# Products of a matrix of ones in TensorE's waits, in a two-layer float32 trunk

## The chip, the cores and the metric

The kernel runs on one core of one Trainium2 chip. The metric is the device time of one execution in microseconds (us), given as the median of several runs. PE is TensorE (its weight loads are listed apart as PEld), DVE is VectorE, ACT is ScalarE, POOL is GpSimd, and SP is the engine that issues most of the transfers.

## The reference

A trunk of two layers over 512 tokens of width 1024, in float32. Each layer adds a branch to the residual stream h; a final RMSNorm closes the trunk.

```python
def reference(x, ln_g, hg_w_in, hg_lb_logits, hg_norm_g, hg_w_out, att_w_in, att_w_out, rel_bias, final_g):
    h = x
    for i in range(DEPTH):                      # DEPTH = 2
        u = rmsnorm(h, ln_g[i])
        y = hgrn2_mixer(u, ...) if i == 0 else dilated_attention_mixer(u, ...)
        h = h + y
    return rmsnorm(h, final_g)
```

Layer 0 is a gated linear recurrence in chunks of 32 tokens, with 16 heads of 128; its in-projection is 1024 by 8192. Layer 1 is attention in three dilation groups with 16 heads of 128; its in-projection is 1024 by 20480. Both have an out-projection of 2048 by 1024. No branch can start before `rmsnorm(h)` is there, and the norm of layer 1 needs the whole output of layer 0.

## The kernel before, in words

**Layout.** h is held transposed in `hT` (128 partitions, 8 column tiles `k`, 512 tokens). The normalized input is `u`, again 8 tiles of 128x512. To multiply float32 data in a faster format, every operand is split into a high part and a remainder, `u_hi` and `u_lo`, `w_hi` and `w_lo`, and each product is three multiplications (`split_matmuls`, L428 to L434; the multiplication itself is L432).

**Engines.** Each engine has its own instruction stream, written out by hand, and they meet through semaphores. SP loads weight tiles (128x1024) into four slots of `raw`; ACT writes `w_hi` (L748, and L770 for the first four), DVE writes `w_lo` (L1036, and L1041 for the first four) and signals `w_ready`. PE accumulates in three banks `proj` and five banks `inner`. PE executes in program order: a wait in its stream holds back all that stands behind it.

**The opening, layer 0.** POOL sets the 128x128 matrix `ones` (L398). PE waits for it (L545), and then for the identity matrix (`const_loaded[0]`, L546) and for x, and transposes x in 32 steps (L554); DVE copies the transposes to `hT` (L1075). Meanwhile ACT squares x (L777) as its four tiles arrive and computes the reciprocal root of the mean square (L780, L782). PE transposes the parameters (L558). DVE then makes a diagonal matrix from the reciprocal roots, `y_f` (L1070), between the seventh and the eighth copy. PE multiplies `ones` by it (L561), which spreads the values over all partitions; ACT copies the result into `rstd` (L785). DVE copies the parameters (L1078, `param_ready`), makes the first `w_lo` (L1041) and then, for each of the 8 tiles, `tmp` (L1051), ACT makes `u_hi` from it (L759) and DVE `u_lo` (L1056, `u_ready`).

**The first values.** `first_values` (L470 to L489) is the first projection of each layer. It goes over the 8 tiles of u; for each it waits for the weights and for `u_ready`, and does 4 token blocks of 3 multiplications, into the three `proj` banks and `inner[0]`. In layer 0 three small products (`bias_rows`, L496) stand in its middle.

**Between the layers.** The last out-projection of layer 0 adds to `hT` (L1221). For each finished column tile ACT squares it (L766) and PE sums the squares over partitions by a multiplication with `ones` (`sum_squares`, L538 to L542, the multiplication is L541). The last two of these stand behind the out-projection (L638, L639). Then ACT computes `rstd` (L894, L896), and DVE and ACT make u of layer 1 as before (L1051, L759, L1056). PE goes on with `first_values(AT, KT)` (L640).

**After that** PE runs heads and value groups in a fixed order, with the small multiplications of the recurrence or of the attention (L576 to L610, L655 to L699) between the tiles of the projection. The final transposes are L526.

Of the kernel before, what the change touches and what calls it, by code (L numbers as in the profile page):

```python
# [36 lines left out]
P = 128  # L37
# [88 lines left out]
def program(nc, x, ln_g, hg_w_in, hg_lb, hg_norm, hg_w_out, at_w_in, at_w_out, rel_bias, final_g,  # L126
            consts, onehot, relmask, out):
    ctx = ExitStack()
    with ctx:
        def sb(name, shape, dt=F32):  # L130
            return ctx.enter_context(nc.sbuf_tensor(name, shape, dt))
# [18 lines left out]
        ones = sb("ones", [P, P])  # L150
# [63 lines left out]
        proj = [ctx.enter_context(nc.psum_tensor(f"proj{i}", [P, S], F32)) for i in range(BANKS)]  # L214
        inner = [ctx.enter_context(nc.psum_tensor(f"inner{i}", [P, S], F32)) for i in range(5)]
# [64 lines left out]
        def wait_emptied(eng, layer, q, e):  # L280

            _, bank, before = layer.event(q, e)
            eng.wait_ge(bank_free[bank], before + 1)
# [16 lines left out]
        def value_bank(layer, q, e):  # L300

            first = 0 if q is None else layer.heads
            if (layer is AT or q is None) and e == first + ST - 1:
                return inner[0]
            return proj[layer.event(q, e)[1]]
# [119 lines left out]
        def _(pe):  # L427
            def split_matmuls(bank, stationary, moving, first, last):  # L428

                ins = None  # L430
                for n, (a, b) in enumerate((("hi", "hi"), ("hi", "lo"), ("lo", "hi"))):
                    ins = nc.tensor.matmul(bank[:, :], stationary(a), moving(b),  # L432
                                           start=(first and n == 0), stop=(last and n == 2))
                return ins  # L434
# [35 lines left out]
            def first_values(layer, u_before):  # L470

                for k in range(KT):
                    if layer is HG and k == KT // 2:
                        bias_rows()
                    number, slot, _ = layer.tile(None, k // 2)
                    if k % 2 == 0:
                        pe.wait_ge(w_ready, number + 1)
                    pe.wait_ge(u_ready, u_before + k + 1)
                    for s in range(ST):
                        _, bank, before = layer.event(None, s)  # L480
                        if k == 0 and layer is AT and s < BANKS:

                            pe.wait_ge(bank_free[bank], before)
                        ins = split_matmuls(value_bank(layer, None, s), lambda a: u[a][:, k, s * P:(s + 1) * P],
                                            lambda b: w[b][:, slot, (k % 2) * S:(k % 2 + 1) * S], k == 0, k == KT - 1)
                        if k == KT - 1:
                            ins.then_inc(proj_done, 1)
                        elif k % 2 and s == ST - 1:
                            ins.then_inc(value_tile_done, 1)  # L489

            def bias_rows():

                pe.wait_ge(const_loaded[5], 16)
                pe.wait_ge(const_loaded[7], 16)
                for g in range(GROUPS):
                    nc.tensor.matmul(inner[1 + g][0:H, 0:EXT], relb_sb[:, g * H:(g + 1) * H],  # L496
                                     onehot_sb[:, g * EXT:(g + 1) * EXT], start=True, stop=True).then_inc(ext_done, 1)
# [40 lines left out]
            def sum_squares(k):  # L538

                pe.wait_ge(sq_ready, k + 1)  # L540
                nc.tensor.matmul(p_ss[:, :], ones[:, :], tmp[:, k % 2, :],  # L541
                                 start=(k == 0), stop=(k == KT - 1)).then_inc(ss_done, 1)  # L542


            pe.wait_ge(ones_ready, 1)  # L545
            pe.wait_ge(const_loaded[0], 16)  # L546
            for i in range(ST * KT):
                t, k = i // KT, i % KT
# [12 lines left out]
            nc.tensor.matmul(p_ss[:, :], ones[:, :], y_f[:, :], start=True, stop=True).then_inc(rstd_spread, 1)  # L561


            pe.wait_ge(param_ready, 1)
            first_values(HG, 0)
            pe.wait_ge(ones_r_ready, 1)
# [70 lines left out]

            sum_squares(KT - 2)  # L638
            sum_squares(KT - 1)  # L639
            first_values(AT, KT)  # L640
            for g in range(1, GROUPS):
                for s in range(ST):
# [97 lines left out]
        def _(act):  # L740
# [9 lines left out]
            def copy_values(layer, q, group, e):  # L750
                _, bank, _ = layer.event(q, e)
                number = layer.event(q, e)[0]
                act.wait_ge(proj_done, number + 1)
                nc.scalar.activation(v_sb[group][:, (e - (0 if q is None else layer.heads)) % ST, :],  # L754
                                     value_bank(layer, q, e)[:, :], ACT.Copy).then_inc(bank_free[bank], 1)
# [273 lines left out]
        def _(dve):  # L1029
# [91 lines left out]
            def gate(layer, q, h, g, event):  # L1121

                _, bank, _ = layer.event(q, event)
                dve.wait_ge(sigma_ready, g + 1)
                nc.vector.tensor_tensor(sg[:, :], proj[bank][:, :], eg[:, :], ALU.mult).then_inc(bank_free[bank], 1)  # L1125
# [346 lines left out]
```

## Time and profile before

| | us |
|---|---|
| median of 3 runs | 1659.62 |
| lowest and highest run | 1659.4, 1661.38 |
| the profiled execution, its own time | 1660.9 |
| its span, first to last instruction | 1658.9 |
| PE busy | 1634.7 (99%) |
| DVE busy | 800.4 (48%) |
| ACT busy | 641.3 (39%) |

Busy time of an engine is the time in which at least one of its instructions was running. Matmuls overlap in the records: one of 128x512 that lasts 0.39 us is followed by the next after some 0.23, and it is the distance of their starts that counts for time. The granted clock of TensorE is given for stretches, as a share of full speed: 1.00 is 2.4 GHz and 0.50 is 1.2 GHz. The chain that ended last is followed back from the last instruction, at each step to what released it.

### The profile page before, as it was taken

What the parts mean: (1) busy time and instruction counts of PE and PEld (TensorE: products, weight loads), DVE (VectorE), ACT (ScalarE), POOL (GpSimd) and SP (SyncE); (2) the same over time, 40 slices, a digit from 0 to 9 for tenths busy, and PEclk for the clock granted to TensorE, in tenths of its full rate; (3) what the DMA queues carried; (4) which work ended last, traced back from release to release, by engine and by line L of the source; (5) the groups of instructions that cost most, each with busy time, mean ns of one, the idle gap of its engine ahead of it and who ended that gap; (6) DMA issues with size and microseconds to landing.
All of it is one profiled execution on the core that took longest, in us unless ns stands there. A gap on an engine that the chain in (4) does not pass through costs nothing.

```text
span 1658.9 us, 22066 instructions
## 1 busy us (share of the span) xinstructions
PE 1634.7 (99%) x8249; PEld 1392.4 (84%) x8249; DVE 800.4 (48%) x1395; ACT 641.3 (39%) x1088; POOL 20.8 (1%) x40
## 2 busy tenths in 40 slices
PE   7999999999999999999999999999999999999997
PEld 5888888888886898888898888899888889888886
DVE  6674675575576424444323444333344432443445
ACT  4553453453454333333332343332343332233333
POOL 0000000000000000000000000000000000000000
PEclk9999999999999999999999999999999999999999
DMA  6523223323221344333333333323323332343311
GB/s 202 177 77 100 78 76 89 89 76 89 82 80 42 89 113 96 79 84 61 104 96 96 96 83 89 78 70 118 91 64 92 96 70 89 114 96 85 82 52 64
DMA packets 247997, 149.46 MB, mean 90 GB/s; under 512 B 47040, under 2 KB 227648, under 8 KB 247920
## 3 DMA queue, kind: packets, MB, share of 16 engines
q1 hardware_dynamic: 203328, 139.69, 30.5%
q0 software_dynamic: 2608, 8.39, 1.5%
q10 hardware_dynamic: 41984, 0.27, 1.3%
q8 instruction: 59, 0.97, 0.2%
q14 instruction: 18, 0.15, 0.0%
HBM read 146.02 MB, written 6.50 MB: 92 GB/s over the span
## 4 chain that ended last, share of the span: by engine, by line
PE 96%; DVE 2%; ACT 1%; issue 0%; DMA 0%; SPq 0%; DVEq 0%; ACTq 0%
PE proj L432 82%; PE inner L699 3%; PE inner L667 2%; PE inner L432 2%; PE inner L687 2%; PE inner L655 1%; PE inner L576 1%; PE inner L599 1%; PE inner L602 1%; PE inner L588 1%; PE inner L581 0%; DMA v<-x 0%; DVE v L1421 0%; PE inner L554 0%; PE inner L541 0%
## 5 line engine op out<-in xcount | busy, mean ns | idle before, releaser
L1036 DVE TENSOR_TENSOR w_lo<-raw,w_hi 128x1024 fp32r<-128x1024 f32 x252 | 308.0, 1223 | 484.0 <-ACT w_hi L748 483.0
L432 PE MATMUL proj<-u_hi,w_hi 128*128 128x512 f32 x1280 | 509.7, 398 | 0.0
L432 PE MATMUL proj<-u_hi,w_lo 128*128 128x512 f32 x1280 | 500.2, 391 | 0.0
L432 PE MATMUL proj<-u_lo,w_hi 128*128 128x512 f32 x1280 | 498.9, 390 | 0.0
L748 ACT ACTIVATE w_hi<-raw 128x1024 fp32r<-128x1024 f32 x252 | 265.3, 1053 | 133.6 <-PE proj L432 118.5
L432 PEld LDWEIGHTS proj<-u_hi,w_lo 128*128 128x128 f32 x1280 | 240.3, 188 | 51.7
L432 PEld LDWEIGHTS proj<-u_lo,w_hi 128*128 128x128 f32 x1280 | 240.9, 188 | 48.0
L432 PEld LDWEIGHTS proj<-u_hi,w_hi 128*128 128x128 f32 x1280 | 240.7, 188 | 47.4
L432 PE MATMUL proj<-w_hi,u_hi 128*128 128x512 f32 x472 | 190.2, 403 | 6.7 <-issue 3.7
L432 PE MATMUL proj<-w_lo,u_hi 128*128 128x512 f32 x472 | 187.5, 397 | 0.0
L432 PE MATMUL proj<-w_hi,u_lo 128*128 128x512 f32 x472 | 187.4, 397 | 0.0
L432 PEld LDWEIGHTS proj<-w_hi,u_hi 128*128 128x128 f32 x472 | 120.8, 256 | 19.7 <-issue 8.9
L432 PEld LDWEIGHTS proj<-w_hi,u_lo 128*128 128x128 f32 x472 | 120.8, 256 | 9.1
L432 PEld LDWEIGHTS proj<-w_lo,u_hi 128*128 128x128 f32 x472 | 121.0, 256 | 8.0
L982 ACT ACTIVATE qk<-proj 128x512 f32<-128x512 f32 x96 | 57.0, 594 | 162.6 <-PE proj L432 162.0
L912 ACT ACTIVATE rows<-rows,negm 128x256 f32<-128x256 f32 (+1 forms) x128 | 61.8, 484 | 140.9 <-DVE negm L1319 130.6
L432 PE MATMUL proj<-y_hi,w_hi 128*128 128x512 f32 x256 | 102.9, 402 | 0.9 <-DVE sg L1125 0.7
L432 PE MATMUL proj<-y_hi,w_lo 128*128 128x512 f32 x256 | 99.8, 390 | 0.0
L432 PE MATMUL proj<-y_lo,w_hi 128*128 128x512 f32 x256 | 99.8, 390 | 0.0
L754 ACT ACTIVATE v<-proj 128x512 f32<-128x512 f32 x59 | 35.1, 596 | 138.8 <-PE proj L432 127.2
L1221 DVE TENSOR_TENSOR hT<-hT,proj 128x512 f32<-128x512 f32 x80 | 54.4, 686 | 65.6 <-PE proj L432 65.4
L432 PEld LDWEIGHTS proj<-y_hi,w_hi 128*128 128x128 f32 x256 | 48.1, 188 | 12.3 <-issue 3.0
(162 smaller groups left out, 1420.9 us busy)
## 6 DMA issues: line engine op xcount, KB each, us to landing
raw<-at_w_in SPq DMA_DIRECT2D x160, 512.0 KB, 4.1
raw<-hg_w_in SPq DMA_DIRECT2D x64, 512.0 KB, 4.2
raw<-hg_w_out SPq DMA_DIRECT2D x16, 512.0 KB, 3.5
raw<-at_w_out SPq DMA_DIRECT2D x16, 512.0 KB, 4.4
v<-x SPq DMA_DIRECT2D x4, 512.0 KB, 6.4
bias_tiles<-ext_rows POOLq DMA_DIRECT2D x1, 2048.0 KB, 11.8
bias_tiles<-ext_rows POOLq DMA_DIRECT2D x2, 1024.0 KB, 17.2
bias_n<-bias_tiles POOLq DMA_DIRECT2D x16, 128.0 KB, 4.0
```

What stands on the lines that cost most here:

```text
L432: ins = nc.tensor.matmul(bank[:, :], stationary(a), moving(b), start=(first and n == 0), stop=(last and n == 2))
L576: ins = nc.tensor.matmul(to, aft[:, b * P + c * CH:b * P + (c + 1) * CH], q_steps(b, 0, c, NC - c), start=True, stop=True)
L588: ins = nc.tensor.matmul(p_U[:, b * P:(b + 1) * P], kT[:, b, :], v_sb[0][:, b, h * P:(h + 1) * P], start=True, stop=True)
L667: ins = nc.tensor.matmul(p_S[r // 2][:, ((r % 2) * 2 + i) * P:((r % 2) * 2 + i + 1) * P], qk[:, 2 + 2 * i, s], qk[:, 3 + 2 * i, s], start= ...
L687: ins = nc.tensor.transpose(p_T[n % 2][:, (i % 4) * P:(i % 4 + 1) * P], src, ident[:, :])
L699: ins = nc.tensor.matmul(o, vals, pT[:, i, :], start=(i == 0), stop=(i == len(TILES) - 1), skip_group_check=True)
L748: nc.scalar.activation(w["hi"][:, slot, :], raw[:, slot, :], ACT.Copy).then_inc(hi_ready, 1)
L754: nc.scalar.activation(v_sb[group][:, (e - (0 if q is None else layer.heads)) % ST, :], value_bank(layer, q, e)[:, :], ACT.Copy).then_inc( ...
L912: nc.scalar.activation(probs[:, i, 0:n], probs[:, i, 0:n], ACT.Exp, bias=negm[:, i:i + 1], accum_out=stat[:, i // ST, 1, b:b + 1]).then_in ...
L982: nc.scalar.activation(o, src, ACT.Copy, scale=QSCALE if i in (Q0, Q1, Q2) else 1.0)\
L1036: nc.vector.tensor_tensor(w["lo"][:, slot, :], raw[:, slot, :], w["hi"][:, slot, :].bitcast(F32), ALU.subtract).then_inc(w_ready, 1)
L1221: nc.vector.tensor_tensor(hT[:, k, :], hT[:, k, :], proj[bank][:, :], ALU.add)\
```

## The change

PE gets 37 more multiplications in its stream, each of the 128x128 matrix `ones` by itself, written to a bank whose contents nothing reads: 7 into `proj[2]` after the wait for `ones` and ahead of the wait for the identity matrix, 12 into `proj[2]` between the product of L561 and the wait for the parameters, and 18 into `inner[1]` between the last sum of squares and the first values of layer 1. They carry no wait and no signal. Nothing is removed, and no other engine's stream changes.

```diff
@@ -542,7 +542,13 @@
+            def idle_products(bank, n):
+
+                for _ in range(n):
+                    nc.tensor.matmul(bank[:, 0:P], ones[:, :], ones[:, :], start=True, stop=True)
+
             pe.wait_ge(ones_ready, 1)
+            idle_products(proj[2], 7)
             pe.wait_ge(const_loaded[0], 16)
             for i in range(ST * KT):
                 t, k = i // KT, i % KT
@@ -561,6 +567,7 @@
             nc.tensor.matmul(p_ss[:, :], ones[:, :], y_f[:, :], start=True, stop=True).then_inc(rstd_spread, 1)
 
 
+            idle_products(proj[2], 12)
             pe.wait_ge(param_ready, 1)
             first_values(HG, 0)
             pe.wait_ge(ones_r_ready, 1)
@@ -637,6 +644,7 @@
 
             sum_squares(KT - 2)
             sum_squares(KT - 1)
+            idle_products(inner[1], 18)
             first_values(AT, KT)
```

## Rows read from the trace of the kernel before

**Rows 1.** The page: span, busy time by engine, chain by engine.
```profile
span 1658.9 us, 22066 instructions
...
PE 1634.7 (99%) x8249; PEld 1392.4 (84%) x8249; DVE 800.4 (48%) x1395; ACT 641.3 (39%) x1088; POOL 20.8 (1%) x40
...
PE 96%; DVE 2%; ACT 1%; issue 0%; DMA 0%; SPq 0%; DVEq 0%; ACTq 0%
```

**Rows 2.** Waits of PE, longest first: total us, times, longest.
```profile
PE inner L554 <- DMA ident<-consts: 4.4, 1, 4.4
PE proj L432 <- issue: 3.7, 1, 3.7
PE proj L432 <- DVE u_lo L1056: 3.0, 1, 3.0
PE inner L554 <- DMA v<-x: 1.4, 1, 1.4
```

**Rows 3.** Stretches: length, PE, PEld, DVE, ACT, POOL busy, granted clock, DMA, GB/s.
```profile
15.50:16.00 0.50, 0.00 (x0) 0.00 (x0) 0.45 (x2) 0.00 (x0) 0.00 (x0) 1.00 0.72 101
16.50:17.00 0.50, 0.00 (x0) 0.00 (x0) 0.50 (x1) 0.50 (x1) 0.00 (x0) 0.50 0.53 129
...
23.00:23.50 0.50, 0.50 (x3) 0.38 (x3) 0.50 (x1) 0.06 (x1) 0.00 (x0) 0.94 1.11 336
...
541.50:542.00 0.50, 0.07 (x1) 0.10 (x1) 0.47 (x2) 0.50 (x2) 0.00 (x0) 0.89 0.96 373
```

**Rows 4.** Opening in order of time (start, us); then durations of L554 (ns).
```profile
0.87 0.20 POOL L398 MEMSET ones<- 128x128 f32 x1 [0.29 <-POOLq L1458]
...
7.82 5.26 PE L554 MATMUL inner<-ident,v 128*128 128x128 f32 x24 [1.43 <-DMA v<-x]
...
10.45 1.06 ACT L777 ACTIVATE rows<-v 128x1024 f32<-128x1024 f32 x1 [0.19 <-DMA v<-x]
...
12.03 0.20 ACT L782 ACTIVATE cols<-cols 128x4 f32<-128x4 f32 x1
...
12.99 0.68 DVE L1070 TENSOR_TENSOR y_f<-ident,cols 128x512 f32<-128x512 f32 x1
...
13.72 1.13 PE L561 MATMUL inner<-y_f,ones 128*128 128x512 f32 x2 [0.57 <-DVE y_f L1070]
...
L554 PE MATMUL inner<-ident,v x32: 300/422/473, 4.4 to 12.8; 128*128 128x128 f32 x32
```

**Rows 5.** First values of layer 0 and the chain in them; durations of L526.
```profile
17.89 0.77 PE L432 MATMUL proj<-w_hi,u_hi 128*128 128x512 f32 x1 [3.04 <-DVE u_lo L1056]
...
23.12 0.40 PE L432 MATMUL proj<-w_hi,u_hi 128*128 128x512 f32 x1
...
26.05 2.04 PE proj L432 x9
...
L526 PE MATMUL proj<-ident,hT x12: 272/273/273, 1649.1 to 1650.3; 128*128 128x128 f32 x12
```

**Rows 6.** Between the layers, in order of time.
```profile
537.14 0.30 PEld L541 LDWEIGHTS inner<-tmp,ones 128*128 128x128 f32 x2 [0.75 <-ACT tmp L766]
...
541.14 0.69 DVE L1056 TENSOR_TENSOR u_lo<-tmp,u_hi 128x512 fp32r<-128x512 f32 x1
...
541.93 0.77 PE L432 MATMUL proj<-w_hi,u_hi 128*128 128x512 f32 x1 [3.66 <-issue]
...
545.40 0.40 PE L432 MATMUL proj<-w_hi,u_lo 128*128 128x512 f32 x1
```

**Rows 7.** Chain, one attention step.
```profile
672.92 3.35 PE inner L699 x30
```

**Rows 8.** DVE in the first values of layer 0.
```profile
18.45 0.68 DVE L1056 TENSOR_TENSOR u_lo<-tmp,u_hi 128x512 fp32r<-128x512 f32 x1
...
19.05 1.22 DVE L1041 TENSOR_TENSOR w_lo<-raw,w_hi 128x1024 fp32r<-128x1024 f32 x1
...
20.84 0.68 DVE L1056 TENSOR_TENSOR u_lo<-tmp,u_hi 128x512 fp32r<-128x512 f32 x1
```

## The prediction

> **What bounds the kernel now.** I read the page first: the span is 1658.9 us, PE is busy for 1634.7 of it and carries 96% of the chain that ended last [rows 1]. The reader is to see that no other engine matters for long, so a gain has to come out of PE's own path: its few waits, or the speed at which it runs. The waits of PE come next [rows 2]: the four longest are 4.4 (identity matrix), 3.7 (first tile of layer 1, put down to "issue"), 3.0 (the first tile of u, layer 0) and 1.4 (x), and they stand at the three places of the change. None of them is shortened by it: extra work of PE makes no DMA and no DVE operation earlier by itself. What can change is the clock.
>
> The stretches with the granted clock [rows 3] show it: 1.00 (2.4 GHz) until 16.0, 0.50 (1.2 GHz) from 16.5, and 0.94 in the stretch of 23.0 to 23.5, so back at full speed within a few hundredths of 23.0. PE's last work before the fall is the product of L561, two records that end at 14.85; it then does nothing until 17.89 [rows 4]. The same happens between the layers: the last sum of squares ends at 538.27 (the loads of its two records start at 537.14, and such a pair lasts 1.13 at L561), the stretch of 541.5 to 542.0 reads 0.89, so the clock was full until about 541.9, and the first multiplication starts at 541.93 at the lower clock and PE is back at its full rate by 545.40, where a record lasts 0.40 [rows 3, 4, 6]. So each of the two waits is followed by slow multiplications, all on PE's path.
>
> A third slow stretch isn't in the clock column, which reads 1.00 there: the transposes of L554 have a median of 422 ns, with one of 300 at the end [rows 4], and the same kind at the end of the kernel takes 273 [rows 5]. I read the opening as 1.2 GHz up to about 12.8.
>
> **The cost of one product.** A float32 product of ones by ones (128x128 by 128x128) isn't in the trace. The one call of L561 leaves two records, each transpose of L554 one. The nearest rows are the 30 records of L699, same shape and type, in 3.35 us: 0.112 each, so 0.223 us for a product at 2.4 GHz [rows 7]. At 1.2 GHz the 24 transposes at 7.82 to 13.08 give (5.26 - 0.3) / 23 = 0.215 a record [rows 4], 0.43 a product. Bounds: 0.11, if a product were one fast record, and 0.43. I take 0.223 where the clock is up and 0.43 at the start.
>
> **Seven products at the start.** PE has nothing before the identity arrives; the ones are set at 0.87 + 0.20 = 1.07 [rows 4]. 7 x 0.43 = 3.0, so they end near 4.1 to 4.2, under the wait of 4.4 for the identity. Cost 0; if one of them were late, its excess would move the first eight transposes, which have 1.4 us of slack before the next x tile at 7.82 [rows 2, 4]. What they may bring: the clock may be up before 7.82. PE would have worked from 1.1 to 6.2 (4.4 + 8 x 0.215) almost without a gap, 5.1 us, against 5.1 us of work from 17.89 to 23.0 and 3.4 from 541.93 to 545.3, after which the clock rose. The last transposes wait for x (ACT's last square starts when x arrives, 10.45), so they would end near 10.45 + 8 x 0.11 = 11.3 instead of 13.08, and DVE, which copies them in fours, would be through with the first seven copies by about 12; the diagonal y_f would wait for ACT's 12.03 + 0.20 = 12.23 instead of for DVE at 12.99 [rows 4]. From y_f on the chain is the same (L561, ACT's copy, tmp), so the gain is at most 12.99 - 12.31 = 0.7 us, at least 0 if the clock isn't up, or falls again in the wait for x. I take 0.7, as the working stretch is as long as the longest that the trace needed.
>
> **Twelve products before the first values.** L561's record ends at 14.85, but PE takes the next work before a record ends: a fast 128x128 one lasts 0.273 and the next starts 0.112 later, so 0.16 is overlap and the products start at 14.69 [rows 4, 5, 7]. 12 x 0.223 = 2.68, so they end at 17.37, before the 17.89 of the first multiplication. If y_f is 0.7 earlier, both ends move together. Queued behind them in PE's order is only the wait for the parameters, which DVE copies before it makes the first tmp, and the first values. Cost 0, cover 0.5 us. Gain: the first 12 multiplications take 17.89 to 23.12, 5.23 us; at the spacing that holds at full clock, 2.04 / 9 = 0.227 in the chain, they take 2.72; 0.1 of the difference is the start-up that a first multiplication pays at either clock, so 2.4 us are saved [rows 5]. Can DVE feed a faster PE? It now needs u for the second column at 20.6 and the third at 23.3; u_lo of these is written by 18.45 + 0.68 = 19.13 and 20.84 + 0.68 = 21.52, and w_lo of the second weight tile, which the third column reads, by 20.27 [rows 8]. All in time, so nothing is given back there.
>
> **Eighteen products between the layers.** They start at 538.27 - 0.16 = 538.11 and take 18 x 0.223 = 4.0, to 542.1. The first values could start at 541.93 (u_lo is written at 541.14 + 0.69) [rows 6]. So they overrun by 0.2; bounds by the price of one: none at 0.11, 3.9 late at 0.43. The trace gives 0.43 only for the slow clock, and 0.89 for the stretch in which the products would be ending, so I stay with 0.223 [rows 3]. ACT's chain (rstd, u_hi) and DVE's (tmp, u_lo) don't read what the products write, inner[1], and don't wait for PE. Gain: the first eight multiplications take 541.93 to 545.40, 3.47; fast 8 x 0.227 = 1.82; less 0.1 of start-up: 1.5 us.
>
> SP's and POOL's queues get nothing, and no instruction of theirs moves. 37 more calls are 74 more records on PE among 8249; any cost of fetching them has no row, and I bound it by the "issue" idle of PE, 3.7 at most and 0 at least, and take 0, since that one wait ended as u_lo was written.
>
> **The sum.** 0.7 + 2.4 + 1.5 - 0.2 = 4.4 us. After these two places PE has no wait as long as the 1.4 that is fourth among them [rows 2], so both shifts reach the end. Against the profiled execution (1660.9, which is its span of 1658.9 and 2.0 around it; [rows 1]) that gives 1656.5. That execution is 1.3 above the median of 1659.62; the three runs spread over 2.0. If the excess belongs to profiling, the new median is 1655.2; if it is slow clock that varies from run to run, 1656.5, since the change removes it. I take the middle, **1655.9**.
>
> That the slow stretch varies bears on this. Here it is 12 multiplications after one wait and 8 after the other. [...]
>
> **Rivals.**
> (1) *Forecast, 0.64*: the products hold the clock, 1655.2 to 1656.5.
> (2) *The clock stays up, but the median run had less to lose, or the opening gains nothing*, 0.29. With the trace's excess of 1.3 taken for slow clock the gain is 3.1; without the opening's 0.7 it is 2.4, which is 1657.2, and 0.9 if the layer change also had no slow stretch in that run (1.5), 1658.7. For it: the spread of 2.0 among equal runs. Against: two falls in the one trace, each at a wait that every run has.
> (3) *The products don't count as work for the clock*, 0.03: it falls at 16.2 and 542 as before. By 16.2, seven of twelve are done; the other five at 1.2 GHz (5 x 0.43) end at 18.3, 0.4 after the tile is ready, and they overrun by 0.2 in layer 1: 1659.6 + 0.6 = 1660.2. Against: transposes of the same size raised the clock at 12.8 [rows 4].
> (4) *Slower*, 0.04: the products run at 1.2 GHz when they start between the layers, and so outlast their cover. 18 x 0.43 = 7.7 from 538.1 ends at 545.8, 3.9 after the tile is ready; without any clock gained there, and with L561 slow as well (0.9 later) and its twelve ending at 20.7, 1.9 after that tile is ready, the sum is 6.7 slower, 1666.3. It decides from the price of a product at which cover and work are equal, 3.8 / 18 = 0.21: each hundredth more costs 0.18 here. Against it: the clock was full until 541.9, after nearly four us without any work [rows 3].
>
> **From cases to numbers.** About 0.2% (3.3 us) is what a measurement of this kernel can tell from no change. The forecast sits 3.7 below the median, near that edge, so some of case (1) falls within it, and a little of (2) beyond. Faster by over 0.2% (below 1656.3): 0.64. Within: 0.32. Slower: 0.04. The range takes case (1), with 1.2 below it for a slow stretch that was longer in the runs of before than in this trace, and (2) up to its end: 1654.0 to 1658.7.
>
> **What would show it.** Right: the granted clock is at 1.00 and never falls between 13 and 1640; the first L432 lasts 0.39 to 0.5 and starts at 17.2 (17.9 without the opening's gain); 20 to 30 us holds no record of L432 over 0.55; the eighteen end within 0.2 of 542.1 less the shift of layer 0, and the median duration of L554 is under 0.4. Wrong: a 0.50 after either wait, products 0.4 apart in layer 1, or a new wait of PE for u_lo or w_lo between 18 and 30 us that gives the clock's gain back.

## The result and the profile after

| | before | changed |
|---|---|---|
| median, us | 1661.09 (7 runs) | 1665.28 (7 runs) |
| lowest and highest | 1659.4, 1661.63 | 1663.52, 1667.8 |
| profiled execution: its time, its span | 1660.9, 1658.9 | 1664.45, 1662.5 |

The ratio is 1.0028, with a 95% interval of 1.0018 to 1.0038: the change makes the kernel about 4 us slower. The forecast was 1655.9, with a range of 1654.0 to 1658.7, and the chance given to slower was 4%.

The places that were predicted come first. PE at the two waits of the changed kernel, in order of time (start, us):

```profile
1.13 3.35 PE L548 MATMUL proj<-ones 128*128 128x128 f32 x14 [1.13 <-POOL ones L398]
...
17.43 0.47 PE L432 MATMUL proj<-w_hi,u_hi 128*128 128x512 f32 x1 [0.36 <-DVE u_lo L1064]
...
20.27 0.39 PE L432 MATMUL proj<-w_hi,u_hi 128*128 128x512 f32 x1
...
535.22 4.18 PE L548 MATMUL inner<-ones 128*128 128x128 f32 x36
539.15 0.48 PE L432 MATMUL proj<-w_hi,u_hi 128*128 128x512 f32 x1
539.47 0.39 PE L432 MATMUL proj<-w_lo,u_hi 128*128 128x512 f32 x1
```

The reader sees what was forecast there. The first multiplication of layer 0 starts at 17.43 instead of 17.89, and the thirteenth at 20.27 instead of 23.12 [rows 5], so 2.85 us are gained by then. 0.46 of it was there at the first one; the twelve themselves take 2.84 us instead of 5.23, and these 2.4 are the clock's, granted at 1.00 from 13 to 25 us here and at 0.50 from 17 to 23 before. In layer 1 the eighteen products last 4.18 us, and behind them the multiplications run at full rate from the first on, at a clock of 1.00 from 538 to 546; before, it was 0.50 from 542 to 545 and the full rate was there only from 545.40 [rows 6].

The waits of PE in the changed kernel (total us, times, longest) hold a new line at the top:

```profile
PE proj L432 <- issue: 5.2, 2, 2.7
PE inner L560 <- DMA v<-x: 1.8, 2, 1.5
PE proj L548 <- POOL ones L398: 1.1, 1, 1.1
```

The old waits of 4.4 for the identity, 3.0 for u_lo and 3.7 for "issue" [rows 2] have gone or are filled. In their place "issue" holds back L432 twice. One of the two lies between 830 and 1100 us, the other between 1100 and 1380. There the timeline of PE shows:

```profile
881.57 0.39 PE L432 MATMUL proj<-y_hi,w_lo 128*128 128x512 f32 x1
881.80 0.45 PE L432 MATMUL proj<-u_hi,w_hi 128*128 128x512 f32 x1
884.70 0.39 PE L432 MATMUL proj<-u_lo,w_hi 128*128 128x512 f32 x1 [2.45 <-issue]
...
1159.95 0.49 PE L432 MATMUL proj<-u_hi,w_hi 128*128 128x512 f32 x1
1163.18 0.59 PE L432 MATMUL proj<-u_lo,w_hi 128*128 128x512 f32 x1 [2.73 <-issue]
1163.57 0.63 PE L432 MATMUL proj<-u_hi,w_lo 128*128 128x512 f32 x1
...
1166.13 0.49 PE L432 MATMUL proj<-u_hi,w_lo 128*128 128x512 f32 x1
1166.45 0.39 PE L432 MATMUL proj<-u_hi,w_hi 128*128 128x512 f32 x1
```

The kernel before passed the first of these places without a gap:

```profile
885.65 0.39 PE L432 MATMUL proj<-y_hi,w_lo 128*128 128x512 f32 x1
885.87 0.39 PE L432 MATMUL proj<-u_hi,w_hi 128*128 128x512 f32 x1
886.10 0.39 PE L432 MATMUL proj<-u_lo,w_hi 128*128 128x512 f32 x1
```

A record that reads y is the out-projection, the last work of a pass of the loop over head quads; one that writes proj from u_hi and w_hi is the first head tile of the next pass. So both waits stand at the seams of layer 1's loop, where PE branches back to the loop's start. One multiplication is done, and the next starts 2.9 or 3.2 us later. After the second wait the multiplications that start from 1163.57 to 1166.13 stand 0.43 apart, the spacing that goes with a clock of 0.50 (0.43 as well for the eight between the layers before, 3.47 / 8); after the first wait they stand 0.23 apart. The granted clock says the same (columns as in [rows 3]):

```profile
884.00:886.00 2.00, 1.30 (x6) 1.09 (x6) 0.31 (x1) 0.00 (x0) 0.00 (x0) 1.00 0.08 22
...
1164.00:1165.00 1.00, 1.00 (x4) 0.81 (x3) 0.00 (x0) 0.00 (x0) 0.00 (x0) 0.50 0.80 225
```

**Where the time went.** The same events in both kernels, in us:

| event | before | changed | changed is ahead by |
|---|---|---|---|
| first head tile read, layer 1 (w to u) | 610.48 | 606.15 | 4.33 |
| first seam | 885.87 | 881.80 | 4.07 |
| in the second pass (u to w) | 1066.99 | 1065.60 | 1.39 |
| second seam | 1161.19 | 1159.95 | 1.24 |
| in the third pass (u to w) | 1342.30 | 1345.56 | -3.26 |
| last projection (u to y) | 1617.62 | 1621.13 | -3.51 |

The gain of 4.3 is there and lasts over 270 us. The first seam takes 2.7 of it; the second takes 4.6 with the 0.15 just ahead of it: a gap of 3.0 (3.23 from start to start, less the usual 0.23) and 1.5 of lowered clock (the eight multiplications from 1163.18 take 3.27 us instead of 1.82). Two losses of 0.26 and 0.25 (ahead of the first seam and in the third pass) complete the sum of 7.8 and weren't followed up.

### The profile page after: what moved, and what is told of

It reads as the page before. It is cut to its first block, busy times and chain, and to the rows that moved or that the text cites. A ratio compares the mean times of both kernels' runs of the same rounds, so it can differ in the third digit from the quotient of the medians.

```text
span 1662.5 us, 22214 instructions
## 1 busy us (share of the span) xinstructions
PE 1642.4 (99%) x8323; PEld 1400.1 (84%) x8323; DVE 800.7 (48%) x1395; ACT 641.3 (39%) x1088; POOL 20.8 (1%) x40
## 4 chain that ended last, share of the span: by engine, by line
PE 96%; DVE 2%; ACT 1%; issue 0%; DMA 0%; SPq 0%; DVEq 0%; ACTq 0%
PE proj L432 82%; PE inner L707 3%; PE inner L675 2%; PE inner L432 2%; PE inner L695 2%; PE inner L663 1%; PE inner L583 1%; PE inner L606 1%; PE inner L609 1%; PE inner L595 1%; PE inner L588 0%; DMA v<-x 0%; PE inner L541 0%; DVE v L1429 0%; PE inner L548 0%
## 5 line engine op out<-in xcount | busy, mean ns | idle before, releaser
L432 PE MATMUL proj<-u_hi,w_hi 128*128 128x512 f32 x1280 | 510.4, 399 | 0.0
L432 PE MATMUL proj<-u_lo,w_hi 128*128 128x512 f32 x1280 | 499.7, 390 | 5.2 <-issue 5.2
L432 PE MATMUL proj<-u_hi,w_lo 128*128 128x512 f32 x1280 | 501.0, 391 | 0.0
L432 PEld LDWEIGHTS proj<-u_hi,w_lo 128*128 128x128 f32 x1280 | 240.7, 188 | 57.3 <-issue 5.6
L432 PEld LDWEIGHTS proj<-u_hi,w_hi 128*128 128x128 f32 x1280 | 241.1, 188 | 48.2 <-issue 0.6
L432 PEld LDWEIGHTS proj<-u_lo,w_hi 128*128 128x128 f32 x1280 | 241.2, 188 | 48.0
L432 PE MATMUL proj<-w_hi,u_hi 128*128 128x512 f32 x472 | 189.0, 400 | 0.4 <-DVE u_lo L1064 0.4
L432 PE MATMUL proj<-w_hi,u_lo 128*128 128x512 f32 x472 | 186.6, 395 | 0.0
L432 PE MATMUL proj<-w_lo,u_hi 128*128 128x512 f32 x472 | 186.5, 395 | 0.0
L432 PEld LDWEIGHTS proj<-w_hi,u_hi 128*128 128x128 f32 x472 | 120.6, 256 | 11.6 <-DVE w_lo L1044 2.1
L432 PEld LDWEIGHTS proj<-w_hi,u_lo 128*128 128x128 f32 x472 | 120.6, 256 | 8.7
L432 PEld LDWEIGHTS proj<-w_lo,u_hi 128*128 128x128 f32 x472 | 120.8, 256 | 7.8
L432 PE MATMUL proj<-y_hi,w_hi 128*128 128x512 f32 x256 | 103.0, 402 | 0.9 <-DVE sg L1133 0.7
L432 PE MATMUL proj<-y_hi,w_lo 128*128 128x512 f32 x256 | 99.9, 390 | 0.0
L432 PE MATMUL proj<-y_lo,w_hi 128*128 128x512 f32 x256 | 99.8, 390 | 0.0
L432 PEld LDWEIGHTS proj<-y_hi,w_hi 128*128 128x128 f32 x256 | 48.1, 188 | 12.4 <-issue 3.0
```

## The experiments

Three theories stood after this. **A** (an assumption at this point): PE fetches its code in blocks, and a branch back needs the block behind the loop's first one at once. How soon depends on where the loop starts in its block, and the change moves that start by its own 148 instructions (37 products of 2 weight loads and 2 multiplications; the page counts 22214 records against 22066). **B**: the products between the layers cause the waits. **C**: PE, being early, meets a late partner at the seams. All times stand beside the kernel before on the same chip.

### Only the opening, only the layer change

```diff
-            idle_products(inner[1], 18)
```

> Only the 7 and 12 products of layer 0 (76 records of PE more, with weight loads). Theory A (the waits of 2.5 and 2.7 us come from where the code of PE's second loop lies among the blocks in which instructions are fetched; 76 records move it half as far as 148): no wait put down to issue at the two seams of layer 1's loop, the clock's gain of 2.9 is kept, about 1658.2 against 1661.1. Theory B (the products between the layers cause the waits): the same 1658.2. Theory C (PE being early by 2.9 us runs into a late partner at the seams): waits of 2 us or more at both seams, 1661 to 1665.

1658.25 against 1660.29, ratio 0.9987 (0.9978 to 0.9996). No "issue" wait at a seam; the one of 3.7 at the layer change is back.

```diff
-            idle_products(proj[2], 7)
...
-            idle_products(proj[2], 12)
```

> Only the 18 products between the layers (72 records more). Theory A: no wait at the seams, a gain of 1.2 to 1.6 from the clock, about 1659.7. Theory B: both waits stay, 5.2 us, plus up to 1.5 of lowered clock behind each: 1665 to 1668. Theory C: small or no waits, as PE is early by only 1.4: 1660 to 1663.

1658.82 against 1660.29, ratio 0.9990 (0.9981 to 0.9999), and no "issue" wait at all. Each half makes the kernel faster, by 2.0 and 1.5 us; together they make it 4 slower. Theory B falls, for its products are all here. C could still say that only the sum is early enough; this kernel reaches the first seam at 883.22, against 881.80 in the changed one and 885.87 before.

### The instructions without their work

```diff
-                    nc.tensor.matmul(bank[:, 0:P], ones[:, :], ones[:, :], start=True, stop=True)
+                    nc.tensor.matmul(bank[0:2, 0:2], ones[:, 0:2], ones[:, 0:2], start=True, stop=True)
```

> All 37 products, but with 2 columns each instead of 128: 148 records as in the change, and next to no work, so the clock falls as before the change. It leaves out nothing of the computation. Theory A: both waits of 2.5 to 2.7 us at the seams of layer 1's loop and no gain, 5.2 to 8.5 slower than before, 1666.3 to 1669.6. Theories B (work between the layers) and C (PE early): no waits, 1661 within 1 us.

1667.95 against 1660.29, ratio 1.0046 (1.0032 to 1.0059). The waits of PE, over the whole run and then from 830 to 1100 and from 1100 to 1380 us:

```profile
PE proj L432 <- issue: 8.1, 3, 3.1
PE inner L560 <- DMA ident<-consts: 2.9, 1, 2.9
PE proj L432 <- DVE u_lo L1064: 2.4, 1, 2.4
...
PE proj L432 <- issue: 2.3, 1, 2.3
...
PE proj L432 <- issue: 3.1, 1, 3.1
```

Two of the three lie at the seams, the third is the old one at the layer change, less the one microsecond that the tiny products fill. PE is hardly early here: it reaches the first seam at 885.19, against 885.87 before, and waits, where the kernel above reached it at 883.22 and didn't. So being early isn't what decides, and C falls. 148 instructions with next to no work reproduce the loss: 7.7 us, against the 7.8 of the sum above.

### A few instructions more

```diff
             idle_products(proj[2], 7)
+            for _ in range(2):
+                nc.tensor.matmul(proj[2][0:2, 0:2], ones[:, 0:2], ones[:, 0:2], start=True, stop=True)
```

> The changed kernel with two more products of 2 columns behind the first seven: 8 more records, no work. Theory A, if the loop's first instructions lie a few before the end of a block (PE does 3 to 4 of them before it waits): 8 more move them into the next block, the waits vanish, and the gain of 4.2 shows, about 1656.9. If the loop's start lies just behind a block's end instead, the waits stay at 2.5 us and it is 1665. Theories B and C: as the changed kernel, 1665.

1656.82 against 1660.29, ratio 0.9979 (0.9970 to 0.9988). The first rows of its waits have no "issue":

```profile
PE inner L569 <- DVE y_f L1080: 1.4, 1, 1.4
PE proj L548 <- POOL ones L398: 1.1, 1, 1.1
PE inner L562 <- DMA v<-x: 0.8, 3, 0.3
```

and PE goes through the first seam without a gap:

```profile
880.70 0.49 PE L432 MATMUL proj<-u_hi,w_hi 128*128 128x512 f32 x1
881.03 0.39 PE L432 MATMUL proj<-u_lo,w_hi 128*128 128x512 f32 x1
```

Two products that compute nothing of use turn a loss of 4 us into a gain of 3.5. This is the strongest single result for A, and it beats both kernels. That it is the place and not the work of the two is seen from the next kernel, which has only one. How many of the loop's instructions run before the wait was read from the trace of the changed kernel. Two weight loads and one multiplication do; the next load and the next multiplication start at 884.70, behind the wait:

```profile
881.74 0.19 PEld L432 LDWEIGHTS proj<-u_hi,w_hi 128*128 128x128 f32 x1 [0.20 <-issue]
881.84 0.19 PEld L432 LDWEIGHTS proj<-u_lo,w_hi 128*128 128x128 f32 x1
884.70 0.19 PEld L432 LDWEIGHTS proj<-u_hi,w_lo 128*128 128x128 f32 x1 [2.67 <-issue]
...
881.80 0.45 PE L432 MATMUL proj<-u_hi,w_hi 128*128 128x512 f32 x1
884.70 0.39 PE L432 MATMUL proj<-u_lo,w_hi 128*128 128x512 f32 x1 [2.45 <-issue]
```

No view shows where a block ends: that these three are the ones ahead of its end was the author's estimate from these records.

> The changed kernel with one product of 2 columns more behind the first seven, 4 records. In the changed kernel one multiplication and two weight loads of the loop run before the wait, so about three of its instructions lie ahead of the end of a block. Theory A: 4 more push the loop's start over that end, no waits, 3.5 to 4.2 faster than before. If some further instructions that leave no record (the branch, register operations) lie there too, more than 4 in all, the waits stay and it is 4 us slower than before.

1666.14 against 1661.05, ratio 1.0028 (1.0018 to 1.0039). The estimate of three was too low: with 4 more the waits stay and with 8 more they are gone, so by theory A the count lies between 5 and 8 in the changed kernel, and some that leave no busy record would be among them (which ones wasn't looked at). The wait has moved, though, from behind the loop's first multiplication to ahead of it:

```profile
884.15 0.49 PE L432 MATMUL proj<-u_hi,w_hi 128*128 128x512 f32 x1 [3.18 <-DVE w_lo L1045]
884.48 0.40 PE L432 MATMUL proj<-u_lo,w_hi 128*128 128x512 f32 x1
```

The loads of that multiplication and the next start at 884.14 and 884.25, and no other of the loop comes earlier: by theory A the four additional instructions pushed exactly that multiplication and its loads over the end. The name of DVE in the row misleads. In the changed kernel, where the row read "issue", the same multiplication started at 881.80 with the last w_lo ready at 877.65 + 1.23 = 878.88; that w_lo was ready at 876.66 + 1.23 = 877.89 here, 2.9 us before the multiplication was due, and the one after it at 882.09 + 1.23 = 883.32, 0.8 before the wait ended.

The changed kernel itself once more, beside the same runs of the kernel before:

> The changed kernel once more, beside the kernel before on the same chip: the theory of the code's place says 3 to 6 us slower than before, as this depends on no chip and on no arrival time; both waits of some 2.5 us at the seams.

1665.99 against 1661.05, ratio 1.0028 (1.0018 to 1.0037), with waits of 3.1 and 2.9 at the seams. The loss repeats.

### The size of a block, and the wait as a function of the place

Three kernels with products of 2 columns alone, in other numbers:

```diff
-            idle_products(proj[2], 7)
+            idle_products(proj[2], 45)
...
-            idle_products(proj[2], 12)
+            idle_products(proj[2], 24)
...
-            idle_products(inner[1], 18)
+            idle_products(inner[1], 32)
```

> 101 products of 2 columns in the three waits (45, 24, 32), so 404 records: those of the 37 and 256 more. Theory A with blocks of 256 instructions (the profile's packets of the instruction queue hold 0.97 MB / 59 = 16.4 KB each, which is 256 instructions of 64 bytes): the loop's start lies at the same place of a block again, both waits of 2.5 to 2.7 us are back, 1667 to 1668.5 beside 1660.3 of before. A block of another size, or any dependence on how early PE is: no waits, 1660 to 1661.

1669.73 against 1661.15, ratio 1.0052 (1.0036 to 1.0067). Its waits from 830 to 1100 and from 1100 to 1380 us:

```profile
PE proj L432 <- issue: 3.1, 1, 3.1
PE proj L432 <- issue: 2.5, 1, 2.5
```

With 29, 16 and 24 in the three places:

> 69 products of 2 columns (29, 16, 24), 276 records: half a block beyond the 37. Theory A: no waits at the seams, within 1 us of before (1660.3). If simply more instructions of any number cost the waits: 1668.

1660.60 against 1661.15, ratio 0.9997 (0.9988 to 1.0006), no wait at either seam. With 5, 12 and 16:

> 33 products of 2 columns (5, 12, 16), 132 records, 16 fewer than the 37. Theory A: 16 more instructions of the loop lie in the block of its first one; they are 8 multiplications of 0.23 us, so PE works 1.8 us longer before it needs the next block, and each wait shrinks from 2.7 to about 0.9 us; 1662 to 1663. If the wait is all or nothing at the seam: 1660.3 or 1667.9.

1662.77 against 1661.15, ratio 1.0011 (1.0001 to 1.0020); the two seams:

```profile
PE proj L432 <- issue: 0.8, 1, 0.8
PE proj L432 <- issue: 0.8, 1, 0.8
```

The period of 256 instructions is what the first two show between them: 404 instructions wait as 148 do, and 276 don't. The third is what theory A says of a part of a block: with 16 more of the loop's instructions inside the block, PE has 8 x 0.23 = 1.8 us more to do while the next block comes, and the wait is shorter by about that (2.7 less 1.8 is 0.9; 0.8 was read). The gap has moved as well: it stands behind the loop's ninth multiplication (starts at 888.29 and 889.44) and not behind the first.

In one table, by the instructions that each kernel puts ahead of layer 1's loop:

| instructions added | rest after 256 | waits at the two seams, us |
|---|---|---|
| 0 (before) | 0 | none |
| 52, 72, 76 | the same | none |
| 132 | 132 | 0.8, 0.8 |
| 148 (changed, once more, 2 columns) | 148 | 2.5 and 2.7; 3.1 and 2.9; 2.3 and 3.1 |
| 152 | 152 | 3.2, 2.8 |
| 156 | 156 | none |
| 276 | 20 | none |
| 404 | 148 | 3.1, 2.5 |

The fetches themselves are in the traces: q8 of the page, the instruction queue, in packets of 16384 bytes (64 for each of 256 instructions, if a packet is one block: an estimate from the two numbers). Around the first seam (us; landed is start and duration together):

| kernel | the loop's first multiplication | packets start at | the second one has landed | PE goes on at |
|---|---|---|---|---|
| before | 885.87 | 882.86, 886.17, 899.44 | 887.05 | no wait |
| changed | 881.80 | 878.77, 882.23, 888.39 | 883.23 | 884.70 |
| 4 more | 884.15 (due at 880.81) | 878.35, 881.64, 886.80 | 882.65 | 884.15 |
| 8 more | 880.70 | 877.67, 881.11, 903.42 | 882.09 | no wait |
| 132 instead of 148 | 886.36 | 883.35, 886.95, 892.48 | 888.05 | 889.44 |

The queue's rows don't name its engine, nor what code a packet holds; that these belong to PE's return is read from their times. In all twelve traces, wherever the loop starts, one packet starts 2.4 to 3.0 us before the loop's first multiplication is due, and the second 3.1 to 4.1 us behind it, with a wait or without. What the place of the loop's start decides is how much PE has left to do until the second is there. All twelve waits at the seams, in six kernels, end 1.3 to 1.5 us after the second packet has landed; what PE does in that time isn't shown.

It also matters how long the loop is. Packets of this queue in the kernel before, from 44 to 171 us (the first pass of layer 0's loop) and from 610 to 886 (the first of layer 1's):

```profile
q8 instruction: 6, 0.10, 0.3%
...
q8 instruction: 12, 0.20, 0.3%
```

From 167 to 445 us the queue has none, though PE returns to the start of layer 0's loop twice there (170.96 and 297.42). In all twelve traces the second and third pass of that loop draw no packet, and its seams have no wait. The second pass of layer 1's loop, from 886 to 1161, draws 13 more. So the shorter loop's code seems to be kept, and the longer one's is fetched in each pass.

### The same work in fewer instructions

```diff
-            idle_products(proj[2], 7)
+            wide_products(proj[2], 1)
+            idle_products(proj[2], 3)
...
-            idle_products(proj[2], 12)
+            wide_products(proj[2], 3)
...
-            idle_products(inner[1], 18)
+            wide_products(inner[1], 4)
+            idle_products(inner[1], 2)
```

A wide product multiplies `ones` by itself four times over, 512 columns in one call.

> The work of the 37 products in 52 records instead of 148: one product of 512 columns and 3 of 128 in place of the 7, 3 of 512 in place of the 12, 4 of 512 and 2 of 128 in place of the 18. Theory A: the clock is held as in the changed kernel, and no wait at the seams: a gain of 3.5 to 4.3 over before, as with the 8 extra records, 1656 to 1656.8. If the clock's gain needed the many small products: 1658 to 1660.

1657.28 against 1661.15, ratio 0.9978 (0.9969 to 0.9987), and no "issue" wait. By theory A this was expected, as 52 more instructions are near to before. The gain of 3.9 is what the change was worth by the prediction's sum, less half a microsecond.

## Why the prediction was wrong, point by point

**The step that failed** is the one on fetching: "any cost of fetching them has no row, and I bound it by the 'issue' idle of PE, 3.7 at most and 0 at least, and take 0". The cost isn't in the fetching of the 37 products. It comes 340 us after the last of them, through the place of a loop that the change doesn't touch, and twice: 5.2 us of waits in the profile and 1.5 of lowered clock behind one of them, in all 7.8 us by the table above. A bound from one wait, paid once, couldn't hold it, and no rival had it. Of the 9.4 us between forecast and result, 7.8 are the losses listed above; 0.8 are the kernel before, which the forecast took at 1660.3 (1655.9 + 4.4) and seven runs put at 1661.09, and by 0.8 the changed kernel's median lies above its profiled run. Without the waits the forecast would have stood: the kernel with 8 more instructions ran at 1656.82 and the wide form at 1657.28, both within the forecast's range. The list of what would prove the forecast wrong has the same gap: of new waits it names only those between 18 and 30 us.

It could have been asked. The page's row of the instruction queue has 59 packets of 16.4 KB each for 0.97 MB, and the trace of before shows when they come: in every pass of layer 1's loop, at its seams too, and none in the later passes of layer 0's. What the waits depend on is seen from the runs alone: they come back with 256 instructions more (404 against 148) and not with 128 more (276), and they stand where PE branches back. In the changed kernel the loop's first multiplication runs on time, at 881.80, and the next one waits until 884.70, so it is the block after the one with the loop's start that comes late: the first packet starts at 878.77, some 3 us ahead, and the second lands at 883.23. The wait falls from some 3 us (148 added) over 0.8 (132) to nothing (76) as more of the loop's first instructions lie in the first of the two. How far before the block's end the loop starts in the kernel before wasn't measured directly: 5 to 8 instructions in the changed kernel and its 148 make 153 to 156. From the table it follows that 52 to 76 more cost nothing, 132 a part, and 156 nothing again.

**The clock's gain was right.** The traces give the clock only as a share of full speed, and no run shows it in GHz: 2.4 and 1.2 GHz stand for the readings 1.00 and 0.50. A gain of 2.4 us was forecast for the twelve multiplications and 1.5 for the eight. The two halves gave 2.0 and 1.5 by their medians, the wide form 3.9 and the padded one 3.5 in all; the trace of the changed kernel is 4.3 ahead at 606 us. The start-up of 0.1 had no source in the prediction; the changed kernel shows it, with 2.84 for the twelve against 12 x 0.227 = 2.72. What a place has to lose isn't fixed, which the prediction's second rival allowed for: at the layer change the clock was low from 541.89 to 545.30 in the kernel before, and from 538.55 to 545.38 in the one with products in the opening alone (0.50 in both). In the opening it was 0.50 from 17 to 23 before, and in the kernel with 37 products of 2 columns it was 0.50 from 17 to 19 and 1.00 from 20 to 21. Rival 3, that the products don't count as work for the clock, falls with the same rows, and so does the mechanism of rival 4: the eighteen take 4.18 in records, 3.93 from their first start to that of the next multiplication, and start at full clock. Rival 4 had the right sign by a mechanism that didn't occur.

**The opening's 0.7 was too simple.** The seven products ended at 4.48, 0.3 later than forecast and just as the identity came, and the second x tile was transposed at full rate. Then the clock fell again, which the forecast allowed only as the lower bound. The stretches of the changed kernel (columns as in [rows 3]):

```profile
9.00:10.00 1.00, 0.89 (x5) 0.89 (x6) 0.71 (x2) 0.91 (x1) 0.00 (x0) 0.60 1.03 395
10.00:11.00 1.00, 1.00 (x6) 1.00 (x5) 0.69 (x1) 0.82 (x3) 0.00 (x0) 0.50 1.07 393
...
12.00:13.00 1.00, 0.81 (x5) 0.55 (x3) 1.00 (x2) 1.00 (x2) 0.00 (x0) 0.69 1.03 381
13.00:14.00 1.00, 0.73 (x2) 0.49 (x3) 1.00 (x4) 0.14 (x1) 0.00 (x0) 1.00 1.04 379
```

PE had waited for x from 6.2 to 7.7 before that fall. Most of all, the start of the first multiplication depends on when x arrives: ACT starts its last square of x at 10.45 before, at 10.41 in the changed kernel and at 9.65 in the one with products between the layers alone, which is more than the 0.7 at stake. This last one has no products in its opening and still started earlier than the changed one:

```profile
4.74 6.03 PE L559 MATMUL inner<-ident,v 128*128 128x128 f32 x32 [4.74 <-DMA ident<-consts]
...
16.37 0.77 PE L432 MATMUL proj<-w_hi,u_hi 128*128 128x512 f32 x1 [3.04 <-DVE u_lo L1062]
```

Its first sixteen transposes started some 0.21 apart and the last fifteen 0.11, so PE reached its full rate there without any products (clock 1.00 from 9 to 15). From ACT's last square to the diagonal y_f it took 1.81 us, against 2.54 before and 2.12 in the changed kernel; the kernel with 8 more instructions took 1.82. So the 0.7 exists, the changed kernel's trace had 0.4 of it, and another had all of it without the seven products. The 0.46 between 17.43 and 17.89 can't be put down to the change.

**The rest held.** DVE fed the faster PE in layer 0 without a wait; the eighteen overran their cover by 0.1 (forecast 0.2): u_lo is written at 538.94, and the first multiplication starts 0.21 after that, against 0.10 before.

## What to carry to other kernels

Work that fills a wait can cost nothing where it stands and still cost microseconds far behind it, because it moves the code of every later loop; here that cost 2.5 and 2.7 us of waits at two seams, where the loop was long enough to be fetched again in each pass (12 packets, against 6 in the loop that wasn't). Before a PE instruction is called free, ask where the seams of the loops behind it are, and compare the seams in both traces; a few instructions more or less, or the same work in fewer and larger ones, tell at once whether the place of the code is the cause. Where a change of a few tenths of a per cent is judged, this effect is as large as what is being judged.

## What the runs showed of the hardware that wasn't expected

- A seam of layer 1's PE loop costs a wait of 0 to 3.2 us, by the place of the loop's start in a block of 256 instructions; layer 0's loop, of half the packets, never waited. Four instructions decide between some 3 us and nothing (152 against 156 added).
- After a wait at a seam the clock can be down: the changed kernel multiplied 0.43 apart for 2.6 us after the second seam (wait 2.7; 0.50 from 1163 to 1166) and not after the first (wait 2.5; 1.00 from 884.8 to 888). In the same kernel once more it fell behind both (0.50 from 885 to 888 and from 1165 to 1168), and over the five kernels that waited 2.3 to 3.2 us at each seam it fell behind, or in, seven of the ten waits; behind the two of 0.8 it didn't (1.00). That may be why its seven runs spread over 4.3 us, against 2.2 before; it wasn't tested.
- "Issue" and the name of an engine long done can stand for the same thing: with four instructions more, the wait of 2.5 at the first seam, then 3.2, was put down to DVE's w_lo, ready 0.8 us before the wait ended.
- Products of 512 columns held the clock as well as four times as many of 128: the wide form, in 52 records instead of 148, had 1.00 from 13 to 25 and from 538 to 546 us, as the changed kernel did, and ran at 1657.28 against 1661.15.
